# ScalarE's order in the last branch of a block: weight rounding ahead of the merged sums

**Profiler page.** The page is one execution under the profiler, slowest core; times in us unless marked ns, Lnnn a source line. Parts: engine busy times, 40 slices in busy tenths (PEclk is TensorE's granted clock), DMA queues, the critical chain, the costliest instruction groups (busy, mean ns, idle before and its releaser), DMA issues.

```text
span 2883.4 us, 43972 instructions
## 1 busy us (share of the span) xinstructions
PE 2808.4 (97%) x18476; PEld 2536.3 (88%) x18476; DVE 1968.9 (68%) x2815; ACT 1130.9 (39%) x1476; POOL 537.9 (19%) x408
## 2 busy tenths in 40 slices
PE   8999999989999999999999999999999999999999
PEld 7888897858888888888878999998999999999999
DVE  4867754486767857556577755887676678867665
ACT  4212244374312133122356344445544444545443
POOL 0100100000200101001000100995000129920000
PEclk9999999999999999999999999999999999999999
DMA  7656632202546545355322576553466565535564
GB/s 261 189 164 191 182 104 83 79 1 74 165 153 199 176 140 154 121 158 159 111 88 60 160 195 174 153 177 123 145 171 183 165 180 154 157 120 176 158 188 139
DMA packets 593172, 427.33 MB, mean 148 GB/s; under 512 B 16848, under 2 KB 571088, under 8 KB 592720
## 3 DMA queue, kind: packets, MB, share of 16 engines
q1 hardware_dynamic: 592976, 424.53, 49.8%
HBM read 423.43 MB, written 1.05 MB: 147 GB/s over the span
## 4 chain that ended last, share of the span: by engine, by line
PE 82%; DVE 9%; ACT 4%; DMA 2%; issue 2%; SPq 0%; ACTq 0%; DVEq 0%
PE ps L713 23%; PE ps L715 22%; PE ps L714 22%; DVE w_lo L1861 4%; ACT w_hi L1319 3%; PE ps L998 1%; PE ps L999 1%; PE ps L1000 1%; PE pm L977 1%; PE ps L867 1%; PE ps L868 1%; PE ps L869 1%; DMA raw<-in_w_in 1%; DVE tap_t L2666 1%; PE ps L829 1%
## 5 line engine op out<-in xcount | busy, mean ns | idle before, releaser
L713 PE MATMUL ps<-h_hi,w_hi 128*128 128x256 f32 (+1 forms) x3424 | 1096.0, 320 | 12.9 <-DVE w_lo L1861 12.7
L714 PE MATMUL ps<-h_lo,w_hi 128*128 128x256 f32 (+1 forms) x3424 | 1087.5, 318 | 0.0
L715 PE MATMUL ps<-h_hi,w_lo 128*128 128x256 f32 (+1 forms) x3424 | 1087.3, 318 | 0.0
L1861 DVE TENSOR_TENSOR w_lo<-raw,w_hi 128x2048 fp32r<-128x2048 f32 (+2 forms) x376 | 808.2, 2151 | 304.5 <-ACT w_hi L1319 301.1
L1319 ACT CAST w_hi<-raw 128x2048 fp32r<-128x2048 f32 (+2 forms) x376 | 630.9, 1679 | 443.1 <-PE ps L715 302.1
L713 PEld LDWEIGHTS ps<-h_hi,w_hi 128*128 128x128 f32 x3424 | 653.5, 191 | 61.3 <-DVE w_lo L1861 15.2
L714 PEld LDWEIGHTS ps<-h_lo,w_hi 128*128 128x128 f32 x3424 | 653.9, 191 | 43.8 <-issue 0.2
L715 PEld LDWEIGHTS ps<-h_hi,w_lo 128*128 128x128 f32 x3424 | 653.8, 191 | 43.2
L2690 POOL TENSOR_TENSOR act_lo<-sil,act_hi 128x512 fp32r<-128x512 f32 (+1 forms) x132 | 157.8, 1195 | 1687.6 <-DVE act_hi L2114 1301.3
L713 PE MATMUL ps<-act_hi,w_hi 128*128 128x256 f32 (+1 forms) x1122 | 367.5, 328 | 0.6 <-DVE w_lo L1861 0.5
L714 PE MATMUL ps<-act_lo,w_hi 128*128 128x256 f32 (+1 forms) x1122 | 366.5, 327 | 0.0
(11 more groups left out here) (300 smaller groups left out, 3276.8 us busy)
## 6 DMA issues: line engine op xcount, KB each, us to landing
chunk_w<-in_ada_t SPq DMA_DIRECT2D x128, 512.0 KB, 3.5
raw<-in_w_in SPq DMA_DIRECT2D x62, 1024.0 KB, 5.3
raw<-in_ffn_pre_wi SPq DMA_DIRECT2D x88, 512.0 KB, 5.3
raw<-in_ffn_post_wi SPq DMA_DIRECT2D x88, 512.0 KB, 5.2
raw<-in_ffn_pre_wo SPq DMA_DIRECT2D x32, 704.0 KB, 4.5
raw<-in_ffn_post_wo SPq DMA_DIRECT2D x32, 704.0 KB, 4.7
raw<-in_w_ffn_gate SPq DMA_DIRECT2D x44, 512.0 KB, 4.0
raw<-in_w_ffn_up SPq DMA_DIRECT2D x44, 512.0 KB, 5.3
```

Source lines behind the costliest of these rows:

```text
L713: pe.matmul(o, hi, x_hi[:, k, tok], start=k == 0, stop=False)
L714: pe.matmul(o, hi, x_lo[:, k, tok], start=False, stop=False)
L715: return pe.matmul(o, weights(w_lo[u.low], u, k, m * P, P), x_hi[:, k, tok], start=False, stop=k == u.run.kc - 1)
L1861: nc.vector.tensor_tensor(w_lo[u.low][:, 0:n], whole[:, 0:n], w_hi[u.slot][:, 0:n].bitcast(F32), ALU.subtract).then_inc(lo_ready, 1)
```

**Timings so far.**

- time, median of 3 runs: 2882.97 us (2882.14 to 2883.65)
- the profiled execution's own time: 2885.47 us
- span of the profile: 2883.4 us
- mean granted TensorE clock: 0.997
- busy: PE: 2808.4 us (97%)
- busy: DVE: 1968.9 us (68%)
- busy: ACT: 1130.9 us (39%)
- busy: POOL: 537.9 us (19%)
- HBM read: 423.43 MB, 147 GB/s over the span

**Computes.**

```python
for l in range(DEPTH):                      # DEPTH = 2
    h = rms_norm(x, g_mix[l])
    proj = h @ w_in[l]
    ...                                     # four branches: a, b, c, d
    y_b = jax.nn.silu(layer_norm(u, cb_ln_g[l], cb_ln_b[l])) @ w_ob[l]     # 512 -> 1024
    gates = jax.nn.sigmoid(gate_in + b_gate[l]).reshape(bsz, seq, N_BRANCH, dm)
    merged = (gates[:, :, 0] * y_a + gates[:, :, 1] * y_b
              + gates[:, :, 2] * y_c + gates[:, :, 3] * y_d)
    x = x + merged @ w_merge[l]                                            # 1024 -> 1024
    h2 = rms_norm(x, g_ffn[l])
    ...                                     # feed-forward part
```

**Modification.** Only ScalarE's program changes, and only in the branch whose sums are merged (`s.next` is set), which is the last one of each of the two layers. In the first step ScalarE rounds the weights of u2 and u3; in each later step it rounds the weights of one unit further than before, ahead of the sums of that step. The order becomes: weights of u2, weights of u3, sums of u0, weights of m0, sums of u1, weights of m1, sums of u2, sums of u3. VectorE's and TensorE's programs, the loads, the buffers and the number of instructions stay as they are.

```diff
             def branch_splits(s):
+                ahead = 1 if s.next is not None else 0
                 for j in range(s.run.n):
                     if s.late:
                         late(s.late[j // 2], j % 2)
-                    split_ahead(Unit(s.run, j))
+                    if not j or not ahead:
+                        split_ahead(Unit(s.run, j))
+                    if ahead and j + 1 < s.run.n:
+                        split_ahead(Unit(s.run, j + 1))
                     if s.centre is not None and j == 0:
                         column_deviations(s.centre)
                     if s.centre is not None and j == 2:
```

**Effect.** The edit hardly moved the run time (-0.22%).

| | before | after |
|---|---|---|
| time, median of 16 runs each | 2883.43 us | 2877.53 us |
| lowest and highest | 2881.58 to 2889.06 us | 2874.74 to 2881.05 us |
| ratio after to before | | 0.9978, 95% interval 0.997 to 0.9986 |
| span of the profile | 2883.4 us | 2875.8 us |
| busy PE, DVE, ACT | 2808.4, 1968.9, 1130.9 us | 2807.8, 1968.1, 1131.3 us |

The kernel became faster by 0.22%: 2883.43 x 0.0022 = 6.3 us, and by the interval 4.0 to 8.7 us; the two medians lie 5.9 us apart. The ratios in this document compare fast runs alone, and one run of 10493.82 us, of the kernel that keeps TensorE busy in its wait, counts in none of them. The engines do the same work in both kernels. What went is waiting.

The account below looks back on a forecast made before the run. TensorE, busy 97%, was held at the seam by the VectorE-ScalarE ring; 1.80 and 1.55 us, perhaps 0.3 more, made about 3.4 us per layer, 6.8 us for both: 2876.2 us, range 2873.6 to 2879.8 us.

Parts of the forecast that it names:

- a ring: Between last branch and merge, VectorE adds, ScalarE rounds sums then weights; VectorE idles 1.80 us before u3's, 1.78 before m0's.
- Both waits count in full: At the seam, VectorE's whole 1.80 us idle before u3's low weights goes, and 1.55 us of that before m0's.
- m0's load as the new pace: Before m0, the load takes 5.3 us, so the high part is ready at 2095.3; about 0.2 us of wait stays.
- "Perhaps 0.3 us more" from the last sums: On VectorE up to m1's low weights: perhaps 0.3 us more, as the last sums no longer stand behind m1's weights.
- VectorE's gain was carried to TensorE one to one: At the seam, VectorE's 3.35 us and perhaps 0.3 more became about 3.4 us for each layer of the kernel.
- nothing behind the seams that took the gain back: Behind the seam TensorE sets the pace again, so nothing should take back the about 3.4 us for each layer.
- the 0.2% line: Whole kernel's time: chance 0.62 for faster by over 0.2%, 0.34 for within 0.2%, 0.04 for slower by over 0.2%.

**Why the prediction was right, and what it left out.**

The terms first. The last branch of a layer has four units of weights, u0 to u3, and the merge that follows has m0 to m3; "sums" are the branch's gated products, added up unit by unit, which the merge takes as its data; "low weights" are what the rounding of a unit's weights leaves. Lengths at this seam are counted from the issue of m0's load, up to the end of m0, the end of m1, or VectorE's start on m1's low weights.

**The main cause.** Between the last branch and the merge the engines ran in a ring: VectorE added a unit's products, ScalarE rounded those sums, only then the next weights, and VectorE stood idle until these were there, 1.80 us ahead of u3's low weights and 1.78 or 1.79 us ahead of m0's in each of the two layers. The change takes the weights out of the ring. With it VectorE reaches m1's low weights 3.50 us earlier in the first layer (14.26 us behind the issue of m0's load, against 17.76) and 3.71 us in the second, and TensorE ends m1 3.72 and 3.78 us earlier. The time fell from 2883.43 to 2877.53 us, a ratio of 0.9978 (0.997 to 0.9986).

On ScalarE one late input held up work whose input was there. Its timeline in the kernel before:

```profile
2091.79 0.71 ACT L1811 CAST h_hi<-spare 128x256 fp32r<-128x256 f32 x2 [4.50 <-DVE spare L1890]
2092.41 1.04 ACT L1319 CAST w_hi<-raw 128x1024 fp32r<-128x1024 f32 x1
```

ScalarE stood idle for 4.50 us ahead of the sums of u0, and u3's weights, whose load was issued at 2085.22 us and landed 3.9 us later, at 2089.1, were rounded only behind them, from 2092.41. The Trainium skill's page "TensorE: Matmul & The Clock Gate" lists the queues of ScalarE and VectorE in its opening table as strict first-in, first-out. The trace agrees.

**Both waits count in full, though TensorE saw less of one.** The prediction took VectorE's idle time, not TensorE's, as the price. That held. TensorE's own two waits in the kernel before, for u3 and for m0:

```profile
2094.83 0.39 PE L713 MATMUL ps<-ob_hi,w_hi 128*128 128x256 f32 x1 [0.91 <-DVE w_lo L1861]
2101.03 0.39 PE L713 MATMUL ps<-h_hi,w_hi 128*128 128x256 f32 x1 [3.07 <-DVE w_lo L1861]
```

With u3's weights alone ahead m1 ended 1.97 and 1.77 us earlier, although TensorE had waited only 0.91 us for u3; with m0's alone, where it had waited 3.07 us, 2.09 and 1.95 us. With both, and m1's left where it was, m0 ends as early as with the whole change (16.45 and 16.61 us, against 16.54 and 16.61).

**m0's load as the new pace.** It was forecast that m0's weights, landed 5.3 us after their issue, would leave about 0.2 us of the second wait. In the first layer ScalarE began them at 2093.11 us, on their landing, and VectorE was held for 0.10 us; in the second layer it was not held at all. The worth of the two waits was forecast as 3.35 us (1.80 and 1.55; 1.78 less 0.2 is rather 1.58) and VectorE's gain measured as 3.50 and, in the second layer, 3.71 us.

**"Perhaps 0.3 us more" from the last sums.** Of this 0.06 us came: from m0's low weights to m1's VectorE took 7.12 us in place of 7.18. With m1's weights left behind u2's sums it took 7.18 us, and m0 ended no later.

**The step that missed: VectorE's gain was carried to TensorE one to one.** The sum had no term for TensorE's clock. In the kernel before, the clock fell to half shortly after m0 had begun, behind 3.07 us of waiting, and m0 took 7.5 us and ended at about 2108.5 us, after m1's low weights (about 2108.1). So m1 started on m0's end, later than VectorE would have let it. With the change the clock stays at 1.00, m0 ends 4.07 and 4.11 us earlier, and m1 starts on its low weights. Of the 0.57 and 0.40 us by which m0's end gained more than VectorE, 0.22 and 0.07 us are left at m1's end. TensorE kept busy in that wait, in the old order, shows the clock's part by itself: m0 ended 0.61 and 0.48 us earlier, m1 0.20 and 0.07 us, and VectorE's part stayed at 17.77 us. The clock is a small part of the gain, not its cause. In all, a layer gained 3.72 and 3.78 us at m1's end where 3.4 were forecast.

**What came out at the end.** 6.8 us were forecast for both layers. The traces show 7.5 us at the ends of m1 and 7.6 in the span, and they show nothing behind the seams that took the gain back, as forecast; but the two profiled executions differ elsewhere too (at 122 us the kernel after stood 2.8 us ahead, at the first seam 0.2), so this close agreement is in part chance. The time gained 6.3 us, 4.0 to 8.7 by the interval, in which both 6.8 and 7.5 lie. That the measured 2877.53 us came within 1.4 us of the forecast 2876.2 is finer than these runs can tell, and so is the side of the 0.2% line: 0.22% was measured, with 0.14 to 0.30% by the interval.

**What to carry to other kernels.**

Where two engines prepare the next work for a third and also finish the last, look at the order of each one's program: an instruction whose input is late holds up those behind it whose inputs are long there. Price such a reordering by the idle time of the engine that paces the chain, here 1.8 us for each of two waits, and not by the busiest engine's own wait, which showed 0.9 us for one and 3.1 us for the other. Then look at what else hung on that wait, such as a clock that fell or a unit that ran long, and measure it one unit further on: here m0 ended half a microsecond earlier with the clock kept up, and m1 0.2 us or less.

**What the runs showed of the hardware.**

In the kernel before, TensorE waited 3.07 us for m0's low weights, up to 2101.03 us. Its granted clock was still at the full level as m0 began and fell to half over a microsecond later. The windows below give start and end, length, busy time of PE, PEld (TensorE's weight load), DVE, ACT and POOL with instruction counts, granted clock, busy share of the DMA engines and GB/s:

```profile
2101.00:2102.00 1.00, 0.97 (x8) 0.97 (x9) 0.97 (x2) 0.00 (x0) 0.00 (x0) 1.00 1.05 372
2102.00:2103.00 1.00, 1.00 (x8) 0.82 (x7) 0.97 (x3) 0.67 (x3) 0.00 (x0) 0.68 0.38 131
```

It read 0.50 from 2103 to 2105 us. With u3's weights alone ahead TensorE waited 2.46 us for m0, up to 2097.16 us, and the clock fell as well, this time already in the wait, at about 2096.8. Windows of that run:

```profile
2094.00:2097.00 3.00, 0.71 (x6) 0.50 (x5) 2.18 (x1) 0.78 (x1) 0.00 (x0) 0.97 1.09 353
2097.00:2099.00 2.00, 1.84 (x8) 1.84 (x9) 1.93 (x5) 0.53 (x2) 0.00 (x0) 0.50 1.05 351
2099.00:2101.00 2.00, 2.00 (x14) 2.00 (x13) 1.93 (x5) 2.00 (x3) 0.00 (x0) 0.69 0.22 73
```

In the second layer waits of 3.07 and 2.47 us were followed by a fall too, about 0.2 us and 0.8 us after m0 had begun. Over the four seams the moment of the fall went from 0.3 us ahead of m0's first matmul to 1.3 us behind it. With waits of 1.20 us (m0's weights alone ahead) and 0.78 us (the whole change) the clock stayed at 1.00 throughout the seam.

The Trainium skill's page "TensorE: Matmul & The Clock Gate" says in its Part 1, on the clock gate, that the measured ratios of the gate are half and full only. The windows agree: in steps of 0.1 us the window from 2102 to 2103 us reads 1.00 up to 2102.3, 0.83 in the step of the fall, and 0.50 behind it.
